# Forget sums moved behind the S5 input products on TensorE, their copy moved up on ScalarE, and the decay table loaded in two parts

## The chip, the cores and the metric

The kernel runs on one core of a Trainium2 chip. The time is device microseconds (us) of one execution of the whole program, taken as the median of several runs; lower is better.

## The reference

A trunk of two layers on 256 tokens of width 1024. Each layer is a feed-forward half step, a mixer of three parallel head groups, and a second feed-forward half step, with a layer norm after each. Cut to the mixer, where the change lies:

```python
def forgetting_attention(q, k, v, log_f):            # 6 heads of 64, 256 tokens, blocks of 128 queries
    c = jnp.cumsum(log_f, axis=-1)                   # the forget sums: one row of 256 per head
    ...
        logits = jnp.einsum('bhqd,bhkd->bhqk', qb, kb) * scale
        logits = logits + (c[:, :, q0:q1, None] - c[:, :, None, :q1])
        logits = jnp.where(mask, logits, -jnp.inf)
        p = jax.nn.softmax(logits, axis=-1)
        outs.append(jnp.einsum('bhqk,bhkd->bhqd', p, vb))
    ...

def hybrid_mixer(x, w_in, ...):
    z = x @ w_in                                     # conv input, gate, q, k, v, forget logits, S5 input
    out_a = gelu(a_gate) * rg_lru(causal_depthwise_conv(a_x, conv_w, conv_b), ...)
    out_b = forgetting_attention(heads(q), heads(k), heads(v), log_sigmoid(f_logit + fox_b_f))
    out_c = s5_ssm(c_u, ...)
    o = concatenate([rms_norm(out_a, g_a), rms_norm(out_b, g_b), rms_norm(out_c, g_c)])
    return o @ w_out
```

The term `c[q]` is constant along a row of the softmax and drops out, so the kernel adds only `-c[k]` and the causal mask to the scores.

## The kernel before

Each engine runs one program written out by hand in source order, for layer 0 and then layer 1, and waits on named semaphores. There is no scheduler: an instruction that waits holds everything behind it on its engine.

Weights come in pieces of up to 1 MB through a ring of five slots, loaded from SP's queue. ScalarE rounds a piece into `whi` (L719, called `ahead_mix(m)` in the mixer), VectorE subtracts to get the rest in `wlo` (L1140, the same name), and TensorE multiplies with three products per pair (`mm3`, L1710 to L1712) or, in the feed-forward parts, with L1749 and L1752.

In the mixer TensorE goes through the projection in 18 events `z_event(0)` to `z_event(17)`, and between them it places the small products of the three groups:

- **S5**: `s5_inputs` (L2014) fills banks 2 and 3. VectorE then has a chain of ten operations (`s5_turn_back`, `s5_scans`, `s5_turn_on`, L1515 to L1534), and `s5_outputs` (L2031) follows on TensorE.
- **RG-LRU**: `conv(f)` on VectorE is three taps (L1491) for each of three tiles f. `conv(0)` stands ahead of the S5 chain, `conv(1)` and `conv(2)` behind it. TensorE's `gates(f)` (L2051) waits for `conv(f)` to be done (semaphore `conv_step`).
- **Attention**: `forget_sums` (L2057, L2058) makes the sums of all heads in bank 4. ScalarE copies them with a minus sign into `crow` (L1035, rows of `mixbuf`). GpSimd (POOL) stores `crow` to the DRAM tensor `forget_sums` (L666), waits, loads it back broadcast to 128 partitions into the table `decayed` (L668), waits, and adds the causal mask in two operations over all six heads (L672, L674). VectorE's `attn_logits(h)` (L1607, L1609) adds bank scores and table. For h = 0 it waits for `scores(0)` of TensorE and for both mask operations (`decay_masked`, 2).

Behind `attn_logits(0)` and `(1)` come the exponentials on ScalarE (`attn_exp`, L999), the scaling on VectorE (L1621, L1623), and the turn of the probabilities on TensorE (`turn_probs(0)`, L1715), which in TensorE's order stands right behind `z_event(13)`. Then come `glu` (L2103), `scores(1)` (L2070), `turn_probs(1)` and `z_event(14)`.

On VectorE `ahead_mix(4)` and `ahead_mix(5)` stand between `conv(2)` and `attn_logits(0)`. On TensorE the order around the change is:

```python
z_event(7); s5_inputs(); z_event(8); z_event(9); forget_sums(); z_event(10); gates(0)
z_event(11); gates(1); gates(2); s5_outputs(); scores(0); z_event(12); outputs_back()
z_event(13); turn_probs(0); glu(); scores(1); turn_probs(1); z_event(14)
```

Of the kernel before, what the change touches and what calls it, by code (L numbers as in the profile page):

```python
# [14 lines left out]
ALU = mybir.AluOpType  # L15
ACT = mybir.ActivationFunctionType
# [4 lines left out]
P = 128  # L21
DEPTH, SEQ, DM, DFF = 2, 256, 1024, 2816
# [4 lines left out]
HEADS, HD = 6, 64  # L27
# [88 lines left out]
def trunk(nc, x, w, out):  # L116
    ctx = ExitStack()
    with ctx:
        ctx.enter_context(nc.allow_non_contiguous_dma(reason="small parameters"))

        def sb(name, shape, dt=F32):
            return ctx.enter_context(nc.sbuf_tensor(name, shape, dt))
# [26 lines left out]
        mask = sb("mask", [P, P])  # L149
# [22 lines left out]
        decayed = sb("decayed", [P, HEADS, 3, P])  # L172
# [30 lines left out]
        crow = mixbuf[:, 3, :]  # L203
# [38 lines left out]
        sums = nc.dram_tensor("forget_sums", [DEPTH, HEADS, SEQ], F32, kind="Internal").ap()  # L242
        banks = ctx.enter_context(nc.psum_tensor("bank", [P, 8, 512], F32))
        bank = [banks[:, i, :] for i in range(8)]

        def sem(name):
            return ctx.enter_context(nc.semaphore(name))
# [46 lines left out]
        c_ready = sem("c_ready")  # L294
        oc_done = sem("oc_done")
        decay_tanh = sem("decay_tanh")
        c_evac = sem("c_evac")
# [3 lines left out]
            "xT_turned", "xT_hi_done", "xT_lo_done", "xtok_step", "z_half", "z_evac",  # L301
            "conv_first", "conv_step", "gates_ready", "gate_sig", "decay_done",
            "rg_v", "s5_v", "dgd_ready",
            "f_v", "f_a",             "c_stored", "c_loaded", "decay_masked", "s_ready", "l_done", "nmx_done", "p_done", "rrec_done", "pn_done", "pt_ready", "pt_evac",
            "pv_done", "ob_evac", "o_hi", "o_lo", "o_sq", "ss_ready", "gstd_done", "grstd_done", "proj_ready",
            "proj_evac"))
        of_layer = [Layer(*(sem(f"{n}{l}") for n in Layer._fields)) for l in range(DEPTH)]
# [58 lines left out]
        def z_bank(e):  # L366
            return e % 2 if e < 4 else 5 if e < 6 else e % 2
# [126 lines left out]
        def _(pool):  # L494
# [27 lines left out]
            for L in range(DEPTH):  # L522
                ly, prev = of_layer[L], of_layer[L - 1] if L else None
# [121 lines left out]
                n = 1  # L645
# [15 lines left out]

                def decays_masked():

                    causal = mask[:, :].rearrange("p (o n) -> p o n", o=1).to_broadcast([P, HEADS, P])
                    pool.wait_ge(c_evac, L + 1)
                    pool.dma_start(sums[L], crow[0:HEADS, :]).then_inc(ly.c_stored, 16)  # L666
                    pool.wait_ge(ly.c_stored, 16)
                    pool.dma_start(decayed[:, :, 1:, :].rearrange("p h a n -> p h (a n)"),  # L668
                                   sums[L].rearrange("(o h) n -> o h n", o=1).to_broadcast([P, HEADS, SEQ]))\
                        .then_inc(ly.c_loaded, 16)  # L670
                    pool.wait_ge(ly.c_loaded, 16)
                    pool.tensor_tensor(decayed[:, :, 0, :], decayed[:, :, 1, :], causal, ALU.add)\  # L672
                        .then_inc(ly.decay_masked, 1)
                    pool.tensor_tensor(decayed[:, :, 2, :], decayed[:, :, 2, :], causal, ALU.add)\  # L674
                        .then_inc(ly.decay_masked, 1)

                decays_masked()

                def attn_scale(h):
# [33 lines left out]
        def _(act):  # L713
            A = nc.scalar

            def split_hi(n):

                act.wait_ge(raw_loaded[slot(n)], loaded(n))
                A.activation(body(whi, n), body(raw, n), ACT.Copy).then_inc(hi_done, 1)  # L719
# [29 lines left out]
            for L in range(DEPTH):  # L749
                ly, prev = of_layer[L], of_layer[L - 1] if L else None  # L750
# [165 lines left out]
                def ahead_mix(m):  # L916
                    split_hi(base + MIX_BASE + m + LEAD)

                def z_wait(e):
                    if e % 2 == 0:  # L920
                        act.wait_ge(ly.z_half, e // 2 + 1)
                    else:
                        act.wait_ge(pieces_used, used(L, MIX_BASE + e // 2))

                def evac(e, dst, fn=ACT.Copy, **kw):
                    z_wait(e)
                    A.activation(dst, bank[z_bank(e)][:, 0:SEQ], fn, **kw).then_inc(ly.z_evac, 1)
# [31 lines left out]
                def conv_tap(f):  # L959

                    act.wait_ge(ly.z_evac, 5 + f)
                    A.activation(xa[:, f, :], ax[:, f, 0:SEQ], ACT.Identity, bias=prow("conv_b", f),
                                 scale=prow("conv_w", f)).then_inc(ly.conv_first, 1)
# [63 lines left out]
                evac(7, ax[:, 1, 3:])  # L1027
                conv_tap(1)
                ahead_mix(4)
                evac(8, ax[:, 2, 3:])  # L1030
                conv_tap(2)
                evac(9, gg[:, 0, :])

                act.wait_ge(c_ready, L + 1)
                A.activation(crow[0:HEADS, :], bank[4][0:HEADS, 0:SEQ], ACT.Copy, scale=-1.0).then_inc(c_evac, 1)  # L1035
                ahead_mix(5)
                query_out(10, 0)
                gate_sigmoids(0)
# [64 lines left out]
        def _(vec):  # L1103
# [38 lines left out]
            for L in range(DEPTH):  # L1142
                ly, prev = of_layer[L], of_layer[L - 1] if L else None
# [456 lines left out]
                def attn_logits(h):  # L1600
                    vec.wait_ge(ly.s_ready, h + 1)
                    if h >= 2:
                        vec.wait_ge(ly.pt_ready, h - 1)
                    if h == 0:
                        vec.wait_ge(ly.decay_masked, 2)
                    S = bank[6 + h % 2]
                    V.tensor_tensor_reduce(prob[h % 2][:, 0:P], S[:, 0:P], decayed[:, h, 0, :], 1.0, -3e38, ALU.add, ALU.max,  # L1607
                                           mx[:, h, 0:1]).then_inc(ly.l_done, 1)
                    V.tensor_tensor_reduce(prob[h % 2][:, P:], S[:, P:384],  # L1609
                                           decayed[:, h, 1:, :].rearrange("p a n -> p (a n)"), 1.0, -3e38, ALU.add, ALU.max,  # L1610
                                           mx[:, h, 1:2]).then_inc(ly.l_done, 1)
                    vec.wait_ge(ly.l_done, 2 * h + 2)
                    V.tensor_scalar(nmx[:, h, :], mx[:, h, :], -1.0, None, ALU.mult).then_inc(ly.nmx_done, 1)
# [91 lines left out]
        def _(pe):  # L1705
# [30 lines left out]
            for L in range(DEPTH):  # L1736
                ly, prev = of_layer[L], of_layer[L - 1] if L else None
# [242 lines left out]
                def z_free(e):  # L1980

                    if e >= 6:
                        pe.wait_ge(ly.z_evac, {6: 2, 7: 4}.get(e, e - 3))

                def z_event(e, part=range(KD)):

                    n0, h = base + MIX_BASE + e // 2, e % 2
                    pe.wait_ge(lo_done, n0 + 1)
                    z_free(e)
                    c = slice(h * P, (h + 1) * P)  # L1990
                    if e in V_EVENTS:
                        hi, lo = piece(whi, n0, 4, VW), piece(wlo, n0, 4, VW)
                        k0 = 4 * (e // 2)
                        for k in part:
                            ins = mm3(bank[z_bank(e)][:, 0:VW], xT_hi[:, k0 + k, c], xT_lo[:, k0 + k, c], hi[:, k, :],
                                      lo[:, k, :], k0 + k == 0, k0 + k == KD - 1)
                        if part[-1] == 3:
                            ins.then_inc(ly.z_half if h == 0 else pieces_used, 1)
                        return
                    hi, lo = piece(whi, n0, 8, PC), piece(wlo, n0, 8, PC)  # L2000
                    for k in part:
                        ins = mm3(bank[z_bank(e)][:, z_cols(e)], hi[:, k, c], lo[:, k, c], xT_hi[:, k, :],
                                  xT_lo[:, k, :], k == 0, k == KD - 1)
                    if part[-1] == KD - 1:
                        ins.then_inc(ly.z_half if h == 0 else pieces_used, 1)

                def s5_inputs():

                    pe.wait_ge(bst_ready, TURNS * (L + 1))
                    pe.wait_ge(u4_ready, 16 * L + 16)  # L2010
                    pe.wait_ge(ly.z_evac, 4)
                    for i in range(S5_TILES):
                        for r in range(2):
                            ins = T.matmul(banks[:, 2 + r, i * NBLK:(i + 1) * NBLK], bst[:, r, i, :], u4[:, i, 0:NBLK],  # L2014
                                           start=True, stop=True)
                    ins.then_inc(s_summed, 1)
# [37 lines left out]
                def forget_sums():  # L2054

                    pe.wait_ge(ly.f_v, F_V_DONE)
                    T.matmul(bank[4][0:HEADS, 0:SEQ], logf[:, 0, :], tri[:, :], start=True, stop=False)  # L2057
                    T.matmul(bank[4][0:HEADS, P:SEQ], logf[:, 1, :], tri[:, 0:P], start=False, stop=True)\  # L2058
                        .then_inc(c_ready, 1)
# [134 lines left out]
                z_event(6)  # L2194
                z_event(7)
                s5_inputs()
                z_event(8)
                z_event(9)
                forget_sums()
                z_event(10)  # L2200
                gates(0)
                z_event(11)
# [54 lines left out]
```

## Time and profile before

| what | us |
|---|---|
| median of 3 runs | 956.61 |
| lowest and highest | 955.54 and 957.48 |
| the profiled execution, its own time | 960.02 |
| its span, first to last instruction | 958.3 |

The profiled execution took 3.41 us longer than the median of the runs. Its own time is its span and 1.7 us around it. Durations in what follows come from this one execution. The mixer of layer 0 lies at about 200 to 300 us of it, that of layer 1 at about 675 to 775 us.

### The profile page before, as it was taken

The numbers are of one execution on the slowest core, as the hardware profiler recorded it, in microseconds if no ns is written. First come the engines' busy times: TensorE is split into PE (matmuls) and PEld (weight loads), VectorE is DVE, ScalarE is ACT, GpSimd is POOL, SyncE is SP. The second block draws the span as 40 slices with busy tenths as digits, with TensorE's granted clock in tenths as the row PEclk, the third lists the DMA queues.
The fourth block names the chain that finished last, engine by engine and source line by source line (L and its number), as shares of the span: only waits on it lengthen the run. The fifth ranks groups of instructions, "written<-read, shape, count | busy, mean of one in ns | idle before, by whom it ended". The sixth has DMA issues, their size and how long they took to land.

```text
span 958.3 us, 13527 instructions
## 1 busy us (share of the span) xinstructions
PE 945.2 (99%) x5456; PEld 822.5 (86%) x5456; DVE 674.3 (70%) x839; ACT 532.4 (56%) x663; POOL 258.0 (27%) x370
## 2 busy tenths in 40 slices
PE   9999999999899999999999999999999999999997
PEld 8888888899788888888888888888999888888885
DVE  5686688788697665656777866796788976465655
ACT  5644445666884553545556454564869564453552
POOL 5139995010241000000040599931023200000000
PEclk9999999999999999999999999999999999999999
DMA  9855565384245765665477556654843575655641
GB/s 297 291 191 178 194 199 176 114 239 148 93 170 178 236 200 177 190 204 178 142 226 265 189 177 198 196 176 121 234 143 104 179 245 179 200 193 177 197 154 44
DMA packets 133229, 177.01 MB, mean 185 GB/s; under 512 B 4036, under 2 KB 116784, under 8 KB 133168
## 3 DMA queue, kind: packets, MB, share of 16 engines
q1 hardware_dynamic: 130224, 166.84, 54.4%
q0 software_dynamic: 2944, 9.33, 3.0%
q8 instruction: 43, 0.70, 0.3%
q14 instruction: 18, 0.15, 0.0%
HBM read 175.09 MB, written 1.06 MB: 184 GB/s over the span
## 4 chain that ended last, share of the span: by engine, by line
PE 94%; DVE 2%; DMA 2%; ACT 1%; issue 1%; POOL 0%; DVEq 0%
PE bank L1749 30%; PE bank L1752 16%; PE bank L1710 14%; PE bank L1711 14%; PE bank L1712 14%; PE bank L1715 2%; DMA decayed<-forget_sums 1%; PE bank L2014 1%; PE bank L2115 1%; ACT bank L894 1%; DMA forget_sums<-mixbuf 1%; PE bank L2094 1%; PE bank L2103 1%; PE bank L2070 0%; DMA xtok<-in_x 0%
## 5 line engine op out<-in xcount | busy, mean ns | idle before, releaser
L1140 DVE TENSOR_TENSOR wlo<-raw,whi 128x2048 fp32r<-128x2048 f32 (+1 forms) x156 | 359.5, 2311 | 91.3 <-ACT whi L719 90.0
L1749 PE MATMUL bank<-xT,whi 128*128 128x512 f32 x1280 | 319.9, 392 | 0.0
L719 ACT ACTIVATE whi<-raw 128x2048 fp32r<-128x2048 f32 (+1 forms) x156 | 295.8, 1898 | 4.7 <-DMA raw<-in_ffn_w_up 1.8
L1749 PEld LDWEIGHTS bank<-xT,whi 128*128 128x128 f32 x1280 | 232.4, 189 | 43.1
L1752 PEld LDWEIGHTS bank<-xT,wlo 128*128 128x128 f32 x1280 | 174.6, 190 | 12.5
L1752 PE MATMUL bank<-xT,wlo 128*128 128x256 f32 x1280 | 178.5, 282 | 0.0
L1710 PE MATMUL bank<-whi,act_hi 128*128 128x512 f32 x376 | 148.8, 396 | 0.0
L1711 PE MATMUL bank<-wlo,act_hi 128*128 128x512 f32 x376 | 146.8, 390 | 0.0
L1712 PE MATMUL bank<-whi,act_lo 128*128 128x512 f32 x376 | 146.6, 390 | 0.0
L782 ACT ACTIVATE gs<-bank 128x512 f32<-128x512 f32 x40 | 23.9, 598 | 159.0 <-PE bank L1752 159.0
L538 POOL TENSOR_SCALAR xtok<-xn 128x1024 f32<-128x1024 f32 x10 | 15.3, 1529 | 299.9 <-DVE xn L1429 299.9
L1179 DVE TENSOR_TENSOR gs<-bank,gs 128x512 f32<-128x512 f32 x40 | 27.7, 691 | 84.9 <-ACT gs L782 84.8
L1712 PEld LDWEIGHTS bank<-whi,act_lo 128*128 128x128 f32 x376 | 70.6, 188 | 15.2
L1710 PEld LDWEIGHTS bank<-whi,act_hi 128*128 128x128 f32 x376 | 70.7, 188 | 14.3 <-issue 0.7
L1711 PEld LDWEIGHTS bank<-wlo,act_hi 128*128 128x128 f32 x376 | 70.8, 188 | 12.9
L795 ACT ACTIVATE act_hi<-uT 128x512 fp32r<-128x512 f32 x36 | 22.7, 631 | 83.3 <-DVE uT L1173 83.3
L1710 PE MATMUL bank<-xT,whi 128*128 128x256 f32 x224 | 65.2, 291 | 0.0
L1711 PE MATMUL bank<-xT,whi 128*128 128x256 f32 x224 | 63.3, 283 | 0.0
L1712 PE MATMUL bank<-xT,wlo 128*128 128x256 f32 x224 | 63.3, 283 | 0.0
L1185 DVE TENSOR_TENSOR act_lo<-uT,act_hi 128x512 fp32r<-128x512 f32 x36 | 27.7, 769 | 23.9 <-ACT act_hi L795 23.9
L1710 PEld LDWEIGHTS bank<-xT,whi 128*128 128x128 f32 x224 | 42.9, 191 | 1.8 <-issue 1.8
L782 ACT ACTIVATE uT<-bank 128x512 f32<-128x512 f32 x40 | 23.8, 595 | 34.9 <-PE bank L1752 34.9
(321 smaller groups left out, 1207.5 us busy)
## 6 DMA issues: line engine op xcount, KB each, us to landing
raw<-in_ffn_w_up SPq DMA_DIRECT2D x44, 1024.0 KB, 5.4
raw<-in_ffn_w_down SPq DMA_DIRECT2D x44, 1024.0 KB, 5.0
raw<-in_ffn_w_gate SPq DMA_DIRECT2D x43, 1024.0 KB, 5.4
raw<-in_w_in SPq DMA_DIRECT2D x8, 1024.0 KB, 5.3
raw<-in_w_out SPq DMA_DIRECT2D x8, 1024.0 KB, 5.0
raw<-in_w_in SPq DMA_DIRECT2D x12, 512.0 KB, 5.4
raw<-in_w_in SPq DMA_DIRECT2D x4, 780.0 KB, 4.4
lngb<-in_ln_g POOLq DMA_DIRECT2D x6, 512.0 KB, 4.0
```

Source lines behind the costliest of these rows:

```text
L719: A.activation(body(whi, n), body(raw, n), ACT.Copy).then_inc(hi_done, 1)
L782: A.activation(dst.rearrange("p (a n) -> p a n", a=2), banks[:, first:first + 2, SEQ:], ACT.Copy)\
L795: A.activation(hid_tiles(q)[0], src.rearrange("p (a n) -> p a n", a=2), ACT.Copy)\
L1140: V.tensor_tensor(body(wlo, n), body(raw, n), body(whi, n).bitcast(F32), ALU.subtract).then_inc(lo_done, 1)
L1179: V.tensor_tensor(both, banks[:, 4:6, 0:SEQ], both, ALU.add).then_inc(parts_added, 1)
L1185: V.tensor_tensor(lo, src.rearrange("p (a n) -> p a n", a=2), hi.bitcast(F32), ALU.subtract)\
L1710: T.matmul(out, a_hi, b_hi, start=first, stop=False)
L1711: T.matmul(out, a_hi, b_lo, start=False, stop=False)
L1712: return T.matmul(out, a_lo, b_hi, start=False, stop=last)
L1715: return T.transpose(dst, src, ident[:, :])
L1749: T.matmul(bank[bnk + ft][:, :], hi[:, k, c], xT[:, k, :, :].rearrange("p a n -> p (a n)"), start=k == 0, stop=False)
L1752: ins = T.matmul(bank[bnk + ft][:, 0:SEQ], lo[:, k, c], xT_hi[:, k, :], start=False, stop=k == KD - 1)
```

## The change

`forget_sums` stands right behind `s5_inputs` on TensorE instead of behind `z_event(9)`. Its copy on ScalarE stands ahead of the evacuation of `z_event(8)` instead of behind that of `z_event(9)`. GpSimd loads the table `decayed` with two transfers, heads 0 and 1 first, then heads 2 to 5, and masks in four operations instead of two, the first two on heads 0 and 1. `attn_logits(0)` waits for two of the four, `attn_logits(2)` for all.

```diff
 def decays_masked():
-    causal = mask[:, :].rearrange("p (o n) -> p o n", o=1).to_broadcast([P, HEADS, P])
+    causal = mask[:, :].rearrange("p (o n) -> p o n", o=1)
     pool.wait_ge(c_evac, L + 1)
     pool.dma_start(sums[L], crow[0:HEADS, :]).then_inc(ly.c_stored, 16)
     pool.wait_ge(ly.c_stored, 16)
-    pool.dma_start(decayed[:, :, 1:, :]..., sums[L]....to_broadcast([P, HEADS, SEQ])).then_inc(ly.c_loaded, 16)
-    pool.wait_ge(ly.c_loaded, 16)
-    pool.tensor_tensor(decayed[:, :, 0, :], decayed[:, :, 1, :], causal, ALU.add).then_inc(ly.decay_masked, 1)
-    pool.tensor_tensor(decayed[:, :, 2, :], decayed[:, :, 2, :], causal, ALU.add).then_inc(ly.decay_masked, 1)
+    parts = (slice(0, 2), slice(2, HEADS))
+    for h in parts:
+        pool.dma_start(decayed[:, h, 1:, :]..., sums[L][h]....to_broadcast([P, h.stop - h.start, SEQ]))\
+            .then_inc(ly.pair_loaded if h.start == 0 else ly.c_loaded, 16)
+    for h in parts:
+        pool.wait_ge(ly.pair_loaded if h.start == 0 else ly.c_loaded, 16)
+        both = causal.to_broadcast([P, h.stop - h.start, P])
+        pool.tensor_tensor(decayed[:, h, 0, :], decayed[:, h, 1, :], both, ALU.add).then_inc(ly.decay_masked, 1)
+        pool.tensor_tensor(decayed[:, h, 2, :], decayed[:, h, 2, :], both, ALU.add).then_inc(ly.decay_masked, 1)
...
 ahead_mix(4)
+act.wait_ge(c_ready, L + 1)
+A.activation(crow[0:HEADS, :], bank[4][0:HEADS, 0:SEQ], ACT.Copy, scale=-1.0).then_inc(c_evac, 1)
 evac(8, ax[:, 2, 3:])
 conv_tap(2)
 evac(9, gg[:, 0, :])
-
-act.wait_ge(c_ready, L + 1)
-A.activation(crow[0:HEADS, :], bank[4][0:HEADS, 0:SEQ], ACT.Copy, scale=-1.0).then_inc(c_evac, 1)
 ahead_mix(5)
...
-if h == 0:
-    vec.wait_ge(ly.decay_masked, 2)
+if h % 2 == 0 and h < 4:
+    vec.wait_ge(ly.decay_masked, 2 + h)
...
 s5_inputs()
+forget_sums()
 z_event(8)
 z_event(9)
-forget_sums()
 z_event(10)
```

What stands where, engine by engine, in the built programs. TensorE in the mixer of layer 0, before: L2014 is `s5_inputs`, L2057 and L2058 are `forget_sums`, the rows between them are the products of `z_event(8)` and `z_event(9)`.

```order
L1712 MATMUL bank<-xT,wlo 128x256
L2014 MATMUL bank<-u,rgbuf 128x64 x16
L1710 MATMUL bank<-xT,whi 128x256
...
L1712 MATMUL bank<-xT,wlo 128x256
L2057 MATMUL bank<-tri,logf 6x256
L2058 MATMUL bank<-tri,logf 6x128
L1710 MATMUL bank<-xT,whi 128x256
```

TensorE at the same place now, where all lines are four higher.

```order
L1716 MATMUL bank<-xT,wlo 128x256
L2018 MATMUL bank<-u,rgbuf 128x64 x16
L2061 MATMUL bank<-tri,logf 6x256
L2062 MATMUL bank<-tri,logf 6x128
L1714 MATMUL bank<-xT,whi 128x256
```

The two products of the sums moved past the 48 products of two events; nothing else on TensorE moved.

ScalarE in layer 0, before: L719 is `ahead_mix(4)` and then `ahead_mix(5)`, L927 evacuates events 8 and 9, L962 is a first conv tap, L1035 the copy of the sums.

```order
L719 ACTIVATE whi<-raw 128x2048
L927 ACTIVATE ax<-bank 128x256
L962 ACTIVATE xa<-ax,par 128x256
L927 ACTIVATE mixbuf<-bank 128x256
L1035 ACTIVATE mixbuf<-bank 6x256
L719 ACTIVATE whi<-raw 128x2048
```

ScalarE there now.

```order
L724 ACTIVATE whi<-raw 128x2048
L1036 ACTIVATE mixbuf<-bank 6x256
L932 ACTIVATE ax<-bank 128x256
L967 ACTIVATE xa<-ax,par 128x256
L932 ACTIVATE mixbuf<-bank 128x256
L724 ACTIVATE whi<-raw 128x2048
```

The copy moved ahead of three activations.

GpSimd in layer 0, before: the store, the load and the two mask operations, between the last work of the layer norm and the first squares of the S5 output.

```order
L538 TENSOR_SCALAR xtok<-xn 128x1024 x2
L666 DMA forget_sums<-mixbuf 6x256
L668 DMA decayed<-forget_sums 128x6x256
L672 TENSOR_TENSOR decayed<-decayed,mask 128x6x128
L674 TENSOR_TENSOR decayed<-decayed,mask 128x6x128
L694 TENSOR_TENSOR gs<-uT 128x256 x2
```

GpSimd there now.

```order
L538 TENSOR_SCALAR xtok<-xn 128x1024 x2
L666 DMA forget_sums<-mixbuf 6x256
L670 DMA decayed<-forget_sums 128x2x256
L670 DMA decayed<-forget_sums 128x4x256
L677 TENSOR_TENSOR decayed<-decayed,mask 128x2x128
L679 TENSOR_TENSOR decayed<-decayed,mask 128x2x128
L677 TENSOR_TENSOR decayed<-decayed,mask 128x4x128
L679 TENSOR_TENSOR decayed<-decayed,mask 128x4x128
L699 TENSOR_TENSOR gs<-uT 128x256 x2
```

One load became two, two mask operations became four, and nothing else moved.

## Rows read from the trace of the kernel before

**Rows 1.** The page: the chain that ended last, shares of the span by engine.
```profile
PE 94%; DVE 2%; DMA 2%; ACT 1%; issue 1%; POOL 0%; DVEq 0%
```

**Rows 2.** Waits of TensorE, whole span: total us, times, longest.
```profile
PE bank L1715 <- DVE lngb L1623: 2.5, 1, 2.5
```

**Rows 3.** The chain that ended last, layer 0: start, us, what.
```profile
228.96 5.29 DMA forget_sums<-mixbuf
...
234.54 7.68 DMA decayed<-forget_sums
242.30 1.84 POOL decayed L672
...
249.88 3.10 PE bank L2103 x8
```

**Rows 4.** Timeline of TensorE, `z_event(13)` and `z_event(14)` begin, both layers.
```profile
243.68 0.36 PE L1710 MATMUL bank<-xT,whi 128*128 128x256 f32 x1
...
254.33 0.36 PE L1710 MATMUL bank<-xT,whi 128*128 128x256 f32 x1
...
717.46 0.36 PE L1710 MATMUL bank<-xT,whi 128*128 128x256 f32 x1
...
723.73 0.36 PE L1710 MATMUL bank<-xT,whi 128*128 128x256 f32 x1
```

**Rows 5.** TensorE by windows: length, busy (instructions), granted clock, DMA share, GB/s.
```profile
247.00:249.30 2.30, 0.00 (x0) 1.00 0.40 128
...
251.00:252.00 1.00, 1.00 (x4) 0.50 0.13 49
```

**Rows 6.** The chain, layer 1, the products that stand at 249.88 in layer 0.
```profile
720.91 1.73 PE bank L2103 x8
```

**Rows 7.** Timeline of GpSimd, layer 1.
```profile
702.74 0.59 POOL L666 DMA_DIRECT2D forget_sums<-mixbuf  x1 [27.54 <-ACT mixbuf L1035]
706.73 0.92 POOL L668 DMA_DIRECT2D decayed<-forget_sums  x1 [3.40 <-DMA forget_sums<-mixbuf]
712.03 2.26 POOL L672 TENSOR_TENSOR decayed<-decayed,mask 128x768 f32<-128x768 f32 x1 [4.39 <-DMA decayed<-forget_sums]
```

**Rows 8.** Timeline of TensorE, layer 0, around `forget_sums` and at `gates(1)`, `gates(2)`.
```profile
221.51 0.37 PE L1710 MATMUL bank<-xT,whi 128*128 128x256 f32 x1
...
227.44 0.60 PE L2057 MATMUL bank<-tri,logf 128*6 128x256 f32 x2
...
228.19 0.39 PE L1710 MATMUL bank<-xT,whi 128*128 128x256 f32 x1
...
234.90 1.89 PE L2051 MATMUL bank<-xa,wrg 128*128 128x256 f32 x8
```

**Rows 9.** Timeline of ScalarE, layer 0: evacuation of event 8, table load ahead of `attn_exp`.
```profile
224.67 0.39 ACT L927 ACTIVATE ax<-bank 128x256 f32<-128x256 f32 x1 [3.63 <-PE bank L1712]
...
242.35 1.28 ACT L999 ACT_TABLE_LOAD   x1
```

**Rows 10.** All engines by window: busy (PE, PEld, DVE, ACT, POOL), clock, DMA share, GB/s.
```profile
222.90:228.50 5.60, 5.60 (x45) 4.99 (x44) 5.50 (x7) 1.58 (x4) 0.00 (x0) 1.00 0.00 1
```

**Rows 11.** Timeline of VectorE, layer 0: conv taps, split of weights, `attn_logits(0)`.
```profile
231.44 2.96 DVE L1491 SCALAR_TENSOR_TENSOR xa<-ax,par,xa 128x256 f32<-128x256 f32 x6
234.32 4.49 DVE L1140 TENSOR_TENSOR wlo<-raw,whi 128x2048 fp32r<-128x2048 f32 x2
246.10 0.29 DVE L1607 CUSTOM_DVE_ANT_0 lngb<-bank,decayed 128x128 f32<-128x128 f32 x1 [7.30 <-POOL decayed L674]
```

**Rows 12.** Timelines of GpSimd and VectorE in the first feed-forward part, both busy.
```profile
80.29 0.62 POOL L613 TENSOR_TENSOR xn<-mixbuf,pq 128x256 f32<-128x256 f32 x1
80.87 2.67 POOL L614 TENSOR_TENSOR xn<-mixbuf,pq 128x256 f32<-128x256 f32 x1
...
80.42 5.26 DVE L1140 TENSOR_TENSOR wlo<-raw,whi 128x2048 fp32r<-128x2048 f32 x2 [1.11 <-ACT whi L719]
```

**Rows 13.** One form of GpSimd's line L694: ns least/median/most.
```profile
L694 POOL TENSOR_TENSOR rgbuf<-xT_f x6: 608/610/614, 276.0 to 750.4; 128x256 f32<-128x256 f32 x6
```

More of the change, by code:

```diff
@@ L303, in trunk @@
             "rg_v", "s5_v", "dgd_ready",
-            "f_v", "f_a",             "c_stored", "c_loaded", "decay_masked", "s_ready", "l_done", "nmx_done", "p_done", "rrec_done", "pn_done", "pt_ready", "pt_evac",
+            "f_v", "f_a",             "c_stored", "pair_loaded", "c_loaded", "decay_masked", "s_ready", "l_done", "nmx_done", "p_done", "rrec_done", "pn_done", "pt_ready", "pt_evac",
             "pv_done", "ob_evac", "o_hi", "o_lo", "o_sq", "ss_ready", "gstd_done", "grstd_done", "proj_ready",
@@ L667, in decays_masked @@
                     pool.wait_ge(ly.c_stored, 16)
-                    pool.dma_start(decayed[:, :, 1:, :].rearrange("p h a n -> p h (a n)"),
-                                   sums[L].rearrange("(o h) n -> o h n", o=1).to_broadcast([P, HEADS, SEQ]))\
-                        .then_inc(ly.c_loaded, 16)
-                    pool.wait_ge(ly.c_loaded, 16)
[L672 to L675, printed above, removed]
+                    parts = (slice(0, 2), slice(2, HEADS))
+                    for h in parts:
+                        pool.dma_start(decayed[:, h, 1:, :].rearrange("p h a n -> p h (a n)"),
+                                       sums[L][h].rearrange("(o h) n -> o h n", o=1)
+                                       .to_broadcast([P, h.stop - h.start, SEQ]))\
+                            .then_inc(ly.pair_loaded if h.start == 0 else ly.c_loaded, 16)
+                    for h in parts:
+                        pool.wait_ge(ly.pair_loaded if h.start == 0 else ly.c_loaded, 16)
+                        both = causal.to_broadcast([P, h.stop - h.start, P])
+                        pool.tensor_tensor(decayed[:, h, 0, :], decayed[:, h, 1, :], both, ALU.add)\
+                            .then_inc(ly.decay_masked, 1)
+                        pool.tensor_tensor(decayed[:, h, 2, :], decayed[:, h, 2, :], both, ALU.add)\
+                            .then_inc(ly.decay_masked, 1)
                 decays_masked()
```

## The prediction

> **What bounds the kernel now.** I read the page's chain first. It runs through TensorE for 94% of the span [rows 1], so only what makes TensorE wait, or lets its clock fall, can change the time. Then I read TensorE's waits, to see whether the change touches one. The longest is 2.5 us, ahead of the transposes at L1715 and released by VectorE's L1623 [rows 2]. It is the only one in the mixer that the change can reach.
>
> The chain says what is late there. In layer 0 the store of the sums takes 5.29 us and the load of the table 7.68. Two masks of 1.84 us each follow [rows 3], VectorE waits 7.30 us for the second [rows 11], and the probabilities reach TensorE late.
>
> Layer 1 runs the same program 473.78 us later (717.46 against 243.68 for the start of event 13) and shows no such wait: its two transfers start 473.78 and 472.19 us later, but the masks start at 712.03, only 469.73 us later, since both transfers landed sooner [rows 3, 4, 7]. So the price of the wait can be read by comparing layers. From the start of event 13 to that of event 14 it is 10.65 us in layer 0 and 6.27 in layer 1 [rows 4], a difference of **4.38 us**. Of this 2.5 us are the wait. Most of the rest is TensorE's clock: after standing still it shows a granted clock of 0.50, the lower of its two levels (1.2 GHz), and L2103 takes 3.10 us where layer 1 needs 1.73 [rows 3, 5, 6].
>
> **The change part by part.** *The sums move.* They start when `s5_inputs` ends, at 221.51 instead of 227.44, and take 0.75 us [rows 8]. Events 8 and 9 start 0.75 us later, event 10 at its old time. The copy on ScalarE falls into the 3.63 us that this engine waits ahead of evacuating event 8 [rows 9], so it costs nothing. Without that cover it would cost its own length, 0.39 us by the neighbouring evacuation of more rows. The store on GpSimd is issued 5.93 us sooner, at 223.03 instead of 228.96, in a stretch where the DMA engines are idle (share 0.00) [rows 3, 10]. On TensorE two changes between the two kinds of product fall away. Each is worth between nothing and 0.39 us, the whole length of the first product behind it [rows 8]; I take half of that for one, 0.2 us a layer, and nothing where a later wait absorbs it.
>
> *When the table lands.* The store takes 3.7 us in layer 1 (issued at 702.74; the next issue, at 706.73, follows its landing by 0.29 as in layer 0) and 5.29 in layer 0 [rows 3, 7]. Both landed among weight loads, so I take the lower: 226.7. The whole table then took 5.2 us in layer 1 (issue to 712.03 less some hundredths) and 7.68 in layer 0 [rows 3, 7]. No row shows a load in two parts. Bounds: both parts land as the whole did, 5.2 to 7.68 us after 227.0, or the second is up to one issue of 0.92 us later. I put heads 0 and 1 at 229.5 to 231 and the rest at 231.5 to 234.7, nearer layer 1's row, since the weights' load that collided in layer 0 can meet the second part only.
>
> *The logits.* VectorE is through with its splits at 234.32 + 4.49 = 238.8 [rows 11]; `scores(0)` is done when event 12 begins, at about 240.3: event 13 takes 3.1 us (in layer 1 L2103 begins 3.45 us after it, with three transposes of together 0.33 between [rows 4, 6]), event 12 as much ahead of 243.68, and four transposes lie between the two. So `attn_logits(0)` starts some 5.8 us sooner than 246.10. Next late is the exponentials' table on ScalarE, loaded at 242.35 + 1.28 = 243.63 [rows 9]. From the start of `attn_logits(0)` to the turn it took 3.2 us (246.10 to 249.88 less the transposes [rows 3, 11]); I put 0.9 of it at the logits and 2.3 at what follows, so the probabilities are there at about 246.0, ahead of the end of event 13 at 246.8. The 4.38 us of layer 0 go. In layer 1 there was nothing to win.
>
> *What the earlier masks meet.* Before, they ran at 242.30 to 246, with VectorE waiting [rows 3, 11]. Now they run at 230 to 236, where VectorE is busy 5.50 of 5.60 us just before and then runs six conv taps until 234.40 [rows 10, 11]. When both engines work on SBUF, each holds the other up. At 80.29 GpSimd runs an operation of 0.61 us; VectorE's two splits behind it take 5.26 us instead of 4.49, while GpSimd's next operation takes 2.67 instead of 0.61 [rows 11 to 13]. The two take turns. Two operations of GpSimd cost VectorE 0.77 us, or 0.39 each: their own 0.61 less 0.22 in which VectorE would be starting anyway. The four masks are two of 256 elements, 0.61 us each by the nearest row, and two of 512, two thirds of 1.84 or 1.23 us [rows 3, 13]. By the row they cost VectorE 2 × 0.39 + 2 × (1.23 − 0.22) = 2.80 us. Bounds: 0 if they land behind the last tap, and 3.68 if VectorE loses their whole length. No row shows a conv tap beside GpSimd; I take 2.80, because taps like splits read two operands from SBUF.
>
> The Trainium skill (SBUF — State Buffer, section "SBUF: two separate sides") says that VectorE with two SBUF inputs and GpSimd share one pair of ports under an exclusive lock, held for a whole instruction, and the loser is fully blocked. The trace agrees on the taking of turns (2.67 us for 0.61), but VectorE loses 0.77 us to two operations where 1.22 would follow from full blocking. By the rule the masks cost 3.68 us a layer, and the sum below would end at +0.2 us instead of −1.6.
>
> Who waits for the taps? TensorE, at `gates(1)` from 234.90 and `gates(2)` about 0.9 later, 235.8 (half of 1.89) [rows 8]. The last tap ends at 234.40 now, and 2.80 later at 237.2, so `gates(2)` starts **1.4 us late**. Of this some 0.8 is spent at `gates(1)`, whose taps end at 232.92 + 2.80 = 235.7. VectorE's slack of 1.4 us covers the first two masks alone (0.78); the last two break it. Behind the taps stand the splits for events 12 to 15, needed at 240.3 at the earliest and late by no more than TensorE itself. The same holds in layer 1. The 0.2 us of product changes lie ahead of this wait and are absorbed.
>
> *Sum.* −4.38 + 1.4 + 1.4 = **−1.6 us**. Against the profiled execution's 960.02 that gives 958.4. Against the median of the runs, which is 3.41 lower, 956.61 − 1.6 = **955.0 us**. This assumes that the runs outside the profiler carry the same wait in layer 0; the rivals say what if not. A difference under 0.2% (1.9 us) can't be told from none, so the forecast is no change that can be told, on the fast side; its own range, from the 0.2 us a layer and a hold between 2.4 and 3.68 us, is 954.0 to 956.9.
>
> **The rivals.**
> - *Masks hold nobody up.* The second load lands after about 234.7 (the last tap starts at 233.9, pushed 0.8 by the first masks), as it would with layer 0's 5.29 and 7.68 us; the rows of layer 1 speak against it. Then −4.38 − 0.4 = −4.8: 951.8.
> - *One layer held, the other not.* Layers 0 and 1 differed by 4.1 us over the same two transfers [rows 3, 7]. −4.38 + 1.4 − 0.2 = −3.2: 953.4.
> - *The wait of layer 0 belongs to the profiled execution*, and the timed ones run both layers as layer 1. Place: the same two transfers; price: nothing is won and the two holds of 1.4 are paid, +2.8: 959.4, slower. It decides as soon as the wait with its slow clock costs under 0.9 us in a timed run (2.8 − 1.9). For it: layer 1 shows no wait, and the median lies 3.41 us below the profiled time, near the 4.38 that the wait costs. Against it: both layers issue at the same relative times, and nothing in the rows says that the profiler delayed one.
> - *The clock falls at the gates.* A wait of 2.5 us was followed by the lower level [rows 2, 5]; those forecast are 0.8 and 0.6. Price by L2103, 3.10 against 1.73: 1.4 a layer, so 955.0 + 2.8 = 957.8.
> - That the copy isn't earlier at all I leave out: ScalarE waits there.
>
> **How the numbers follow.** Chances: forecast 0.38, no hold 0.19, one layer 0.14, no wait in the timed runs 0.17, clock 0.12. The range from 951.4 (no hold, with some tenths) to 959.0 leaves out most of the fourth case and the tails of both ends, about 2 in 10. Faster by over 0.2% means below 954.7: the two cases of less hold, 0.33, and a good quarter of the forecast, 0.10, so 0.43. Slower means above 958.5: the fourth case and the upper part of the clock case, 0.23. Within 0.2%: 0.34.
>
> **What would show it.** Right: in both layers VectorE's taps of `conv(1)` and `conv(2)` end 2.5 to 3.7 us later against the S5 chain, with the masks on GpSimd between them; TensorE waits for L1495 of VectorE ahead of the gates, about 1.4 us a layer in one or two pieces; no wait ahead of `turn_probs(0)`, with 6.3 us from event 13 to event 14 in both layers; the granted clock stays 1.00. Wrong: masks behind the last tap, taps at their old 0.49 us each, or a wait left ahead of `turn_probs(0)` since the chain over ScalarE's tables is longer than I counted. The total would be wrong with all this right if the kernel before, outside the profiler, has a smaller wait in layer 0.

## The result, and the profile after

| | median us | lowest to highest | runs |
|---|---|---|---|
| before | 956.86 | 955.24 to 959.09 | 14 |
| changed | 958.36 | 957.78 to 958.89 | 14 |

The ratio is 1.0015, with a 95% interval from 1.0008 to 1.0022: **1.5 us slower**. That is inside 0.2%, and clear of noise. The forecast was 955.0, faster by 1.6. The profiled execution of the changed kernel took 958.38 us, 1.64 less than that of before. So the two profiles differ by the amount that was forecast, and the medians of the runs show the other sign. The question for the experiments was which of the two is the change.

The agreement of the profiles is partly luck. The stretch that the change is about runs from the start of `s5_inputs` to that of event 14 on TensorE. Its start in layer 0 before, the end being in [rows 4]:

```profile
218.03 3.68 PE L2014 MATMUL bank<-u,rgbuf 128*128 128x64 f32 x32
```

This stretch took 36.30 us in layer 0 before and takes 33.62 now (217.71 to 251.33 below); in layer 1 it took 31.99 (from 691.74) and takes 33.62. So layer 0 became 2.68 us shorter and layer 1 1.63 longer: 1.05 us in all, where the prediction's terms give 1.6. The other 0.6 us lies outside this stretch, where the prediction has no term.

TensorE's waits over the whole span (total us, times, longest), answering to [rows 2]:

```profile
PE bank L2055 <- DVE xa L1495: 2.5, 4, 0.9
```

The wait ahead of `turn_probs(0)` is gone, and one ahead of the gates has come. The timeline of GpSimd, layer 0, answers to [rows 3, 7]:

```profile
222.83 0.60 POOL L666 DMA_DIRECT2D forget_sums<-mixbuf  x1 [21.33 <-ACT mixbuf L1036]
224.77 1.57 POOL L670 DMA_DIRECT2D decayed<-forget_sums  x2 [1.34 <-DMA forget_sums<-mixbuf]
228.97 1.51 POOL L677 TENSOR_TENSOR decayed<-decayed,mask 128x256 f32<-128x256 f32 x1 [2.63 <-DMA decayed<-forget_sums]
230.45 1.17 POOL L679 TENSOR_TENSOR decayed<-decayed,mask 128x256 f32<-128x256 f32 x1
231.58 1.75 POOL L677 TENSOR_TENSOR decayed<-decayed,mask 128x512 f32<-128x512 f32 x1
233.28 1.48 POOL L679 TENSOR_TENSOR decayed<-decayed,mask 128x512 f32<-128x512 f32 x1
```

VectorE over the same stretch, answering to [rows 11]: the last two additions of the S5 chain and the six taps.

```profile
229.91 1.11 DVE L1537 TENSOR_TENSOR xn<-xn,gin 128x512 f32<-128x512 f32 x1
230.95 1.22 DVE L1538 TENSOR_TENSOR xn<-xn,gin 128x512 f32<-128x512 f32 x1
232.09 4.91 DVE L1495 SCALAR_TENSOR_TENSOR xa<-ax,par,xa 128x256 f32<-128x256 f32 x6
```

All four masks run between 228.97 and 234.76, among these instructions, and each engine's are stretched: the six taps take 4.91 us instead of 2.96 (the first two 1.52 and 1.40, the other four their old 0.48). TensorE's timeline in layer 0, answering to [rows 4, 8] (`s5_inputs`, the two gates, then the start of event 14):

```profile
217.71 3.68 PE L2018 MATMUL bank<-u,rgbuf 128*128 128x64 f32 x32
...
235.62 1.13 PE L2055 MATMUL bank<-xa,wrg 128*128 128x256 f32 x4 [0.93 <-DVE xa L1495]
237.06 1.13 PE L2055 MATMUL bank<-xa,wrg 128*128 128x256 f32 x4 [0.31 <-DVE xa L1495]
...
251.33 0.36 PE L1714 MATMUL bank<-xT,whi 128*128 128x256 f32 x1
```

From event 13 to event 14 both layers now take 6.26 us (245.07 to 251.33, and 715.77 to 722.03). The gates wait 0.93 and 0.31 us, in layer 1 likewise.

### The profile page after: what moved, and what is told of

The parts are those of the page before. It is cut to its first block, busy times and chain, and to the rows that moved or that the text cites. A ratio compares the mean times of both kernels' runs of the same rounds, so it can differ in the third digit from the quotient of the medians.

```text
span 956.6 us, 13533 instructions
## 1 busy us (share of the span) xinstructions
PE 943.9 (99%) x5456; PEld 821.4 (86%) x5456; DVE 681.4 (71%) x839; ACT 532.6 (56%) x663; POOL 263.1 (28%) x376
## 4 chain that ended last, share of the span: by engine, by line
PE 93%; DVE 5%; ACT 1%; issue 0%; DVEq 0%; POOL 0%; POOLq 0%
PE bank L1753 30%; PE bank L1756 16%; PE bank L1714 14%; PE bank L1715 13%; PE bank L1716 13%; PE bank L1719 2%; DVE xa L1495 1%; PE bank L2018 1%; PE bank L2119 1%; ACT bank L899 1%; PE bank L2035 1%; PE bank L2074 1%; PE bank L2098 1%; DVE xn L1529 0%; PE bank L1731 0%
## 5 line engine op out<-in xcount | busy, mean ns | idle before, releaser
L1753 PEld LDWEIGHTS bank<-xT,whi 128*128 128x128 f32 x1280 | 232.4, 189 | 43.0
L1714 PEld LDWEIGHTS bank<-xT,whi 128*128 128x128 f32 x224 | 42.8, 191 | 1.8 <-issue 1.1
L1715 PEld LDWEIGHTS bank<-xT,whi 128*128 128x128 f32 x224 | 42.9, 191 | 0.1
```

Source lines behind the costliest of these rows:

```text
L1714: T.matmul(out, a_hi, b_hi, start=first, stop=False)
L1715: T.matmul(out, a_hi, b_lo, start=False, stop=False)
L1753: T.matmul(bank[bnk + ft][:, :], hi[:, k, c], xT[:, k, :, :].rearrange("p a n -> p (a n)"), start=k == 0, stop=False)
```

## The experiments

Theory A: the masks hold up VectorE's S5 chain and taps, the gates wait for them, and the kernel before pays for its late table only in some executions, by when two transfers land. Theory B, the rival: the moved order or the second load costs the time, and where the masks run matters little; for the kernel before, layer 0 always waits 2.5 us. The first four ran on one chip beside 34 runs of before (median 957.4, from 954.34 to 960.77), the others on a second chip beside 13 runs of before (957.73, from 954.99 to 959.24). The changed kernel itself was not run again in either set, so its 958.36 is compared with them across sets.

**All masks behind the taps** (`e1_masks_behind_taps`), the changed kernel with one line:

```diff
+pool.wait_ge(ly.conv_step, 9)
 for h in parts:
     pool.wait_ge(ly.pair_loaded if h.start == 0 else ly.c_loaded, 16)
```

> The changed kernel with one wait more: GpSimd starts its four masks only when VectorE's last conv tap is done. Theory A (the masks hold up VectorE's S5 chain and taps, and TensorE waits at the gates): the taps end 2.9 us sooner against the S5 chain than in the changed kernel, no wait at the gates in either layer, none ahead of turn_probs(0), each layer 1.5 us shorter: 958.4 - 3.1 = 955.3 us, between 954.9 and 955.8. Theory B (the loss is in the moved order or the second load; where the masks run matters little): 958.4 within 0.6 us, or more if the later masks make the probabilities late.

Measured: 954.80 us (954.38 to 955.37, 12 runs), ratio to before 0.9977 (0.9966 to 0.9987), 0.1 us below the range of theory A. The timelines of GpSimd, VectorE and TensorE in layer 0:

```profile
234.22 2.71 POOL L678 TENSOR_TENSOR decayed<-decayed,mask 128x256 f32<-128x256 f32 x1 [7.83 <-DVE xa L1496]
...
231.17 2.96 DVE L1496 SCALAR_TENSOR_TENSOR xa<-ax,par,xa 128x256 f32<-128x256 f32 x6
...
217.75 3.68 PE L2019 MATMUL bank<-u,rgbuf 128*128 128x64 f32 x32
...
234.57 1.89 PE L2056 MATMUL bank<-xa,wrg 128*128 128x256 f32 x8
...
249.62 0.36 PE L1715 MATMUL bank<-xT,whi 128*128 128x256 f32 x1
```

The taps are back at 2.96 us and the gates run in one piece without a wait. From `s5_inputs` to event 14 it is 31.87 us, where the changed kernel takes 33.62: moving nothing but the masks took 1.75 us off layer 0, and 1.74 off layer 1. The spans of the two profiles, 956.6 and 953.1, and the medians, 3.56 us apart across the two sets, agree with twice that. Theory B falls for the loss: the moved order and the two loads are all still in it.

**The move alone** (`e2_move_only`), the kernel before with only this:

```diff
 s5_inputs()
+forget_sums()
 z_event(8)
 z_event(9)
-forget_sums()
...
+act.wait_ge(c_ready, L + 1)
+A.activation(crow[0:HEADS, :], bank[4][0:HEADS, 0:SEQ], ACT.Copy, scale=-1.0).then_inc(c_evac, 1)
 evac(8, ax[:, 2, 3:])
```

(the copy's old place is removed as in the change)

> The kernel before with the forget sums and their copy moved as in the change, but one load and two masks over six heads. Theory A: the table lands at about 229 to 231 us, two masks of 1.84 us hold VectorE up by 2 x (1.84 - 0.22) = 3.2 us ahead of the last tap, TensorE waits at the gates 1.5 to 2.1 us a layer: 958.4 to 959.5. Theory B, if the split of the load is what costs: 956 or less.

Measured: 959.23 us (958.66 to 960.62), ratio 1.002 (1.001 to 1.003). TensorE's waits:

```profile
PE bank L2050 <- DVE xa L1490: 3.1, 4, 1.2
```

Two masks over six heads (2.12 and 2.29 us here, 1.84 each undisturbed) hold the taps up more than the four of the change, by 3.2 us against 2.9, and the gates wait 3.1 us in all. The split of the load isn't what costs.

**The split alone** (`e3_split_only`), the changed kernel with `forget_sums` and its copy at their old places:

```diff
 s5_inputs()
-forget_sums()
 z_event(8)
 z_event(9)
+forget_sums()
```

(the copy's lines on ScalarE go back in the same way)

> The changed kernel with the forget sums and their copy back at their old places; two loads, four masks. Theory A: the masks run behind the taps, no wait at the gates; what is left of the wait ahead of turn_probs(0) shows in some executions: median 955.3 to 956.9, at or below the kernel before. Theory B, if the split costs: 957.5 or more.

Measured: 955.97 us (955.29 to 956.36), ratio 0.9983 (0.9973 to 0.9993). TensorE's timeline ahead of `turn_probs(0)` in layer 0:

```profile
246.87 0.55 PE L1720 MATMUL bank<-ident,lngb 128*128 128x128 f32 x3 [0.38 <-DVE lngb L1628]
```

No wait at the gates, and 0.38 us is left of the wait for the table. Two masks on two heads take 0.73 us each where two on six take 1.84, so the first logits can start 2.2 us sooner after a load lands. In this execution they start 12.98 us after the store is issued, against 17.14 in the first profile of before; the rest of that gap is in the landings, which differ between executions of one kernel too, as the repeats of before show.

**Only the first pair early** (`e4_first_pair_early`):

```diff
 for h in parts:
+    if h.start:
+        pool.wait_ge(ly.conv_step, 9)
     pool.wait_ge(ly.pair_loaded if h.start == 0 else ly.c_loaded, 16)
```

> The changed kernel, where only the masks of heads 2 to 5 wait for VectorE's last conv tap. Theory A: the first two masks hold VectorE up by 0.8 us, less than the 1.4 us of slack ahead of the gates: no wait at the gates or under 0.2 us a layer, 955.2 to 955.8. Theory B: 958.4.

Measured: 954.62 us (954.26 to 955.43, 11 runs), ratio 0.9971 (0.9962 to 0.998), 0.6 us below the range of theory A. The first two masks run at 228.46 and 229.87, ahead of the taps; these end 0.96 us later against the scans, and TensorE shows no wait at the gates. The slack that the prediction gave to VectorE covers one pair and not both. This and the first experiment beat both kernels; the two can't be told apart.

**The kernel before, profiled twice more** (`b1_before_again`, `b2_before_again`), no edit.

> The kernel before, unchanged, in another profiled execution. Theory A (its wait ahead of turn_probs(0) depends on when the two transfers land, and differs from execution to execution): the time is about 954.8 us plus what the waits of the two layers cost with their slow clock, with store and load landing times other than 5.3 and 7.7 us in layer 0. Theory B (layer 0 always waits 2.5 us and layer 1 never): 959 to 960 us and the same rows as in the first profile.

> The kernel before, unchanged, once more. As for the first repeat: theory A, another pair of waits, and the time follows them; theory B, again 2.5 us in layer 0 alone.

Measured: 959.78 and 956.24 us in these executions. The first is much like [rows 2, 3]: store and load took 5.1 and 7.4 us, the wait ahead of `turn_probs(0)` 2.0 us, and L2103 3.56 us. In the second, on GpSimd and on TensorE in layer 0:

```profile
239.47 1.83 POOL L672 TENSOR_TENSOR decayed<-decayed,mask 128x768 f32<-128x768 f32 x1 [5.19 <-DMA decayed<-forget_sums]
...
246.53 0.55 PE L1715 MATMUL bank<-ident,lngb 128*128 128x128 f32 x3 [0.59 <-DVE lngb L1623]
246.92 1.89 PE L2103 MATMUL bank<-gs,wglu 128*128 128x256 f32 x8
```

The load, issued at 233.37, took about 6 us instead of 7.68, the wait was 0.59 instead of 2.5, and L2103 ran at its full speed, 1.89. The same program, 3.5 us apart, and 3.1 of that lie between `s5_inputs` and event 14 of layer 0 (35.86 and 32.73 us). Layer 0 waited ahead of `turn_probs(0)` in all three profiles and layer 1 in none, so there is a part of theory B in it, and the first repeat by itself came out as theory B said: layer 0 is the later one each time, by an amount that differs.

The timed runs of before carry a sign of the long wait too. Of the 34 beside the first experiments, seven had a mean granted clock of 0.997 or less, as the two profiles with the long wait had; they are seven of the eight slowest, at 958.70 to 960.77 us. The other 27 had 0.998 or 0.999, like the profile with the short wait. The mean does not say where in a run the clock fell, so this is a sign and no proof.

**Fills in place of the masks** (`e5_memset_for_masks`), which leaves out the causal mask and part of the table:

```diff
-pool.tensor_tensor(decayed[:, h, 0, :], decayed[:, h, 1, :], both, ALU.add).then_inc(ly.decay_masked, 1)
-pool.tensor_tensor(decayed[:, h, 2, :], decayed[:, h, 2, :], both, ALU.add).then_inc(ly.decay_masked, 1)
+pool.memset(decayed[:, h, 0, :], -1.0).then_inc(ly.decay_masked, 1)
+pool.memset(decayed[:, h, 2, :], -1.0).then_inc(ly.decay_masked, 1)
```

> The changed kernel with its four masks replaced by four fills of the same tiles by a constant on GpSimd: it leaves out the causal mask and part of the table. The fills write as much and read nothing from SBUF. If the hold comes from reads of both engines, the conv taps keep their undisturbed 0.49 us each, no wait at the gates, 954.5 to 955.2 us. If any work of GpSimd on SBUF holds VectorE up, the taps are late by up to the fills' length, some 1.7 us, less than or about the slack: 954.8 to 956, and VectorE's operations beside the fills are longer.

Measured: 954.60 us (954.19 to 955.43, 10 runs), ratio 0.997 (0.996 to 0.9979), beside before at 957.73. GpSimd's and VectorE's timelines in layer 0:

```profile
230.00 0.53 POOL L676 MEMSET decayed<- 128x512 f32 x1 [0.81 <-DMA decayed<-forget_sums]
230.47 0.53 POOL L677 MEMSET decayed<- 128x512 f32 x1
...
230.17 0.68 DVE L1535 TENSOR_TENSOR xn<-xn,gin 128x512 f32<-128x512 f32 x1
230.77 2.96 DVE L1492 SCALAR_TENSOR_TENSOR xa<-ax,par,xa 128x256 f32<-128x256 f32 x6
```

The addition beside the two large fills takes its undisturbed 0.68 us, where it took 1.22 beside a mask, and the first tap, which begins beside the last fill, is not longer either; the other five run after the fills. From the scans to the last tap it is 8.94 us, as in the kernel before with nothing on GpSimd. So it isn't every work of GpSimd on these tiles that holds VectorE up. The masks differ from the fills in that they read SBUF, and also in their length (0.73 and 1.29 us undisturbed, against 0.32 and 0.53); no run has fills as long as the masks.

**The load of before, twice** (`e6_before_load_twice`):

```diff
-pool.dma_start(decayed[:, :, 1:, :]..., sums[L]...).then_inc(ly.c_loaded, 16)
-pool.wait_ge(ly.c_loaded, 16)
+for k in range(2):
+    pool.dma_start(decayed[:, :, 1:, :]..., sums[L]...).then_inc(ly.c_loaded, 16)
+    pool.wait_ge(ly.c_loaded, 16 * k + 16)
```

> The kernel before with its table loaded twice, the second load behind the first, so that the masks come 5 to 7 us later in both layers. Theory A: the wait ahead of turn_probs(0) then stands in both layers at about 5 us or more each, with TensorE at its lower clock after it: 954.8 plus 2 x (4.5 to 8) = 964 to 971 us. Theory B, if the late table is covered by other work: under 960.

Measured: 972.99 us (969.39 to 974.42, 4 runs), ratio 1.0156 (1.0127 to 1.0186), 2 us above the upper end of what theory A gave. TensorE's waits:

```profile
PE bank L1716 <- DVE lngb L1624: 13.4, 2, 7.9
```

In layer 0 the masks began 5.4 us later after the store's issue than in the first profile of before, and the wait grew by 5.4, from 2.5 to 7.9 us. In layer 1 they began 7.1 us later, and the wait is 5.5 where there was none, so layer 1 had some 1.6 us of slack. The slow clock behind each wait comes on top.

## Why the prediction was wrong in its sign

*What bounds.* Right. The table's lateness in layer 0 is what the kernel before waits for in the mixer, and the change removes it.

*The sums move, the table lands sooner.* Right in direction, too late in size: the store took 1.7 us instead of the 3.7 taken (222.83 to the next issue at 224.77, less 0.29), with the DMA engines at a share of 0.02 meanwhile, and the second load, issued at about 225.5, landed 4.7 us later, at 230.2, ahead of the 231.5 to 234.7 given.

*The masks meet VectorE.* Right. From the start of the scans to the end of the last tap it is 11.85 us in the changed kernel (225.15 to 237.00) and 8.94 with the masks behind the taps (225.19 to 234.13): a hold of 2.91 us against 2.80 forecast. That it came so near is partly luck: undisturbed, the masks take 0.73 and 1.29 us (in the split alone) and not the 0.61 and 1.23 taken, so the prediction's own price, length less 0.22, would have been 3.16, and their whole length is 4.04 instead of 3.68. The Trainium skill (SBUF — State Buffer, "SBUF: two separate sides") says that a VectorE instruction with two SBUF inputs is blocked only by a GpSimd operation that reads SBUF. The fills agree: 0.68 us for the addition beside them.

*What the hold costs TensorE.* The mechanism was right, and the term of 1.4 us a layer too small: 1.75 and 1.74 measured on TensorE's timeline. `gates(2)` starts 1.66 us later against `s5_inputs` than with the masks behind the taps, since the hold is 0.1 larger and the slack 0.1 smaller than taken; its four products, now behind a wait of their own, take another 0.1. The granted clock stayed at 1.00 through both waits, so that rival didn't come about.

*The step that failed* is the term −4.38 us, with the sentence that the runs outside the profiler carry the same wait in layer 0. They carry about half of it. Against 954.80, the kernel with neither wait, the median of before is 2.1 us higher in the first set of runs (956.86, across sets) and 2.6 in the second (957.4); in the third, against the 954.60 of the fills, it is 3.1 (957.73). The fastest runs of before, 954.34 and 954.50, lie where the kernels without either wait do. By its three profiles the wait with its slow clock cost 4.3, 3.9 and 0.7 us, as layer 0 exceeds layer 1 there. The profiled execution, 960.02, stood above all 14 runs of the first set. So the change takes away about 2.1 in the median, where 4.38 was put, and adds 3.5 to 3.6, where 2.8 was put: +1.5 instead of −1.6. Some 2.3 us of the miss come from this step and 0.7 from the two holds. The profile was a true picture of a late execution, not of the median. The rival of this name was the right one in kind, at 959.4 for no wait at all in the timed runs; the truth, 958.36, lies between it and the forecast. The median being 3.41 us below the profile was read as evidence for it and given a chance of 0.17; the further profiles of before show how much weight that gap deserved.

The prediction also took a difference under 0.2% for one that can't be told from none. With 14 runs of each kernel the interval is 0.07% to either side, and the 0.15% stands clear of it.

What stays open is how often the long wait comes in the timed runs, why layer 0's transfers land later than layer 1's in all three profiles of before, and what sets their landing from one execution to the next.

## What to carry to other kernels

Price a wait that ends on a transfer from the spread of the runs, not from one profile: here the profiled time stood 3 us above the median and the wait was priced at 4, and the wait was in the profile more than in the runs. Work that is moved to start sooner on GpSimd and reads SBUF can take its time from VectorE's instructions with two SBUF operands, here 2.91 us for four masks, so ask what VectorE does there and what its slack is; one wait that put the masks behind VectorE's critical stretch turned a ratio of 1.0015 into 0.9977. And a change of two parts can hide a good one: the split alone was 0.17% faster, the move alone 0.2% slower.

## What the runs showed of the hardware that was not expected

- A store of 6 KB from GpSimd's queue landed in 1.7 us with the DMA engines nearly idle (share 0.02), and in 3.7 and 5.3 us among 1 MB loads (shares 0.68 and 0.51) [rows 3, 7].
- GpSimd's fills left VectorE's addition beside them at 0.68 us; its masks stretched the same addition to 1.22 and the first two taps from 0.48 each to 1.52 and 1.40.
- TensorE's waits of 1.2, 0.93, 0.59 and 0.31 us were followed by products at a granted clock of 1.00; those of 2.0, 2.5 and 7.9 us by `glu`'s eight products at 3.56, 3.27 and 3.62 us in the timeline instead of 1.89, with a granted clock of 0.50 behind the wait of 2.5 [rows 5].
